# One stage in place of two: the attention layer's norm and its projections

## What was changed

`norm_stage` is removed (layer 1's attention was its only user) and its work is done inside `attention_project_stage`. Loads are issued in the order: four latent tiles of x, gain, scale and shift of the latents, weight slice 0; two context tiles, their scale and shift; weight slice 1, rope, rot, and the other slices. ScalarE squares all six tiles, with one square root for the latents and one for the context, ahead of any copy. TensorE transposes the four latent tiles, starts the query products, and transposes the two context tiles ahead of products 2 and 4. The value weights share their buffer with x, scale and shift.

```diff
-                    norm_stage(k, x2, 1, ins["norm_mix_g"][1], 0, 1, NT, hT, False)
-                    k.end_stage()
-                    attention_project_stage(k, hT, qT, kT, v)
+                    attention_project_stage(k, x2, hT, qT, kT, v)
...
-        wv = sb("ap_wv", [P, 2, KD * BANK])
+        rows = sb("ap_rows", [P, 12 * D])
+        x, sq, g = rows[:, 0:NT * D].rearrange("p (t c) -> p t c", t=NT), rows[:, NT * D:(NT + 1) * D], rows[:, (NT + 1) * D:(NT + 2) * D]
+        sh, sc = (rows[:, n * D:(n + 2) * D].rearrange("p (r c) -> p r c", r=2) for n in (8, 10))
+        wv = rows[:, 0:2 * KD * BANK].rearrange("p (n c) -> p n c", n=2)
...
+        parts = ((0, LAT), (LAT, NT))
...
         def _(sp):
-            for m in range(NM):
+            for r, (a, b) in enumerate(parts):
+                for t in range(a, b):
+                    sp.dma_start(x[:, t, :], src[t]).then_inc(x_in[t], 16)
+                if r == 0:
+                    sp.dma_start(g, ins["norm_mix_g"][1].partition_broadcast(P)).then_inc(g_in, 16)
+                for dst, at in ((sc, 1), (sh, 0)):
+                    sp.dma_start(dst[:, r, :], k.mods[1, r, at * D:(at + 1) * D].partition_broadcast(P)).then_inc(mod_in[r], 16)
+                if r == 0:
+                    sp.dma_start(w[:, 0, :], ins["w_qk"][0]).then_inc(w_in[0], 16)
+            for m in range(1, NM):
...
-                if m == 0:
+                if m == 1:
                     sp.dma_start(rope[:], ins["rope"]).then_inc(small_in, 16)
                     sp.dma_start(rot[:], ins["rot"]).then_inc(small_in, 16)
+            sp.wait_ge(turned, NT)
             for n in range(2):
                 sp.dma_start(wv[:, n, :], ins["w_v"][n]).then_inc(wv_in, 16)
...
+            def turn(t):
+                pe.wait_ge(h_ready, t + 1)
+                if t >= 2:
+                    pe.wait_ge(copied, t - 1 if t < LAT else t)
+                at = ((4 + 2 * (t % 2)) if t < LAT else 6) * BANK
+                for kt in range(KD):
+                    mm = nc.tensor.transpose(k.flat[:, at + kt * P:at + (kt + 1) * P], x[:, t, kt * P:(kt + 1) * P], k.ident[:])
+                mm.then_inc(turned, 1)
+
+            for t in range(LAT):
+                turn(t)
+            pe.wait_ge(copied, LAT)
             pe.wait_ge(small_in, 32)
             for m in range(NM + 1):
+                if m in (2, 4):
+                    turn(LAT + m // 2 - 1)
+                if m == AH:
+                    pe.wait_ge(copied, NT)
...
         def _(act):
+            def copy_turned(t):
+                act.wait_ge(turned, t + 1)
+                at = (4 + 2 * (t % 2)) if t < LAT else 6
+                nc.scalar.activation(hT[:, :, t * P:(t + 1) * P], k.flat[:, at * BANK:(at + 2) * BANK].rearrange("p (k c) -> p k c", k=KD),
+                                     ACT.Copy).then_inc(copied, 1)
+
+            for r, (a, b) in enumerate(parts):
+                for t in range(a, b):
+                    act.wait_ge(x_in[t], 16)
+                    if t:
+                        act.wait_ge(squared, t)
+                    nc.scalar.activation(sq, x[:, t, :], ACT.Square, accum_out=ss[:, t:t + 1]).then_inc(squared, 1)
+                act.wait_ge(var, r + 1)
+                nc.scalar.activation(sd[:, a:b], sd[:, a:b], ACT.Sqrt).then_inc(root, 1)
+            for t in range(LAT):
+                copy_turned(t)
             for m in range(NM):
+                if m in (2, 4):
+                    copy_turned(LAT + m // 2 - 1)
...
         def _(dve):
+            def find_scales(r):
+                a, b = parts[r]
+                dve.wait_ge(squared, b)
+                V.tensor_scalar(sd[:, a:b], ss[:, a:b], 1.0 / D, EPS, ALU.mult, ALU.add).then_inc(var, 1)
+                dve.wait_ge(mod_in[r], 32)
+                V.scalar_tensor_tensor(out=sc[:, r, :], in0=sc[:, r, :], scalar=1.0, in1=g, op0=ALU.add, op1=ALU.mult).then_inc(sc_ready, 1)
+                dve.wait_ge(root, r + 1)
+                V.reciprocal(inv[:, a:b], sd[:, a:b]).then_inc(inv_ready, 1)
+
+            def norm(t):
+                r = t // LAT
+                dve.wait_ge(sc_ready, r + 1)
+                dve.wait_ge(inv_ready, r + 1)
+                V.scalar_tensor_tensor(out=x[:, t, :], in0=x[:, t, :], scalar=inv[:, t:t + 1], in1=sc[:, r, :], op0=ALU.mult, op1=ALU.mult).then_inc(
+                    scaled, 1)
+                dve.wait_ge(scaled, t + 1)
+                V.tensor_tensor(x[:, t, :], x[:, t, :], sh[:, r, :], ALU.add).then_inc(h_ready, 1)
+
+            dve.wait_ge(g_in, 16)
+            find_scales(0)
+            for t in range(LAT):
+                norm(t)
+            find_scales(1)
+            for t in range(LAT, NT):
+                norm(t)
             dve.wait_ge(small_in, 32)
             for m in range(NM):
```

More of the change, by code:

```diff
@@ L227, in _ @@
                 V.tensor_tensor(x[:, t, :], x[:, t, :], sh[:, r, :], ALU.add).then_inc(h_ready, 1)
[L230 to L330, removed]
@@ L1571, in _, with attention_project_stage @@
                 final_scale(tiles - 1)
-def attention_project_stage(k, hT, qT, kT, v):
+def attention_project_stage(k, src, hT, qT, kT, v):
     nc, ins = k.nc, k.ins
@@ L1580, in attention_project_stage @@
         w = sb("ap_w", [P, RW, KD * P])
-        wv = sb("ap_wv", [P, 2, KD * BANK])
+        rows = sb("ap_rows", [P, 12 * D])
+        x, sq, g = rows[:, 0:NT * D].rearrange("p (t c) -> p t c", t=NT), rows[:, NT * D:(NT + 1) * D], rows[:, (NT + 1) * D:(NT + 2) * D]
+        sh, sc = (rows[:, n * D:(n + 2) * D].rearrange("p (r c) -> p r c", r=2) for n in (8, 10))
+        wv = rows[:, 0:2 * KD * BANK].rearrange("p (n c) -> p n c", n=2)
+        ss, sd, inv = sb("n_ss", [P, NT]), sb("n_sd", [P, NT]), sb("n_inv", [P, NT])
+        x_in, g_in, mod_in = [k.sem(f"n_x_in{t}") for t in range(NT)], k.sem("n_g_in"), [k.sem(f"n_mod_in{r}") for r in range(2)]
+        squared, var, root, inv_ready, sc_ready = k.sem("n_squared"), k.sem("n_var"), k.sem("n_root"), k.sem("n_inv_ready"), k.sem("n_sc_ready")
+        scaled, h_ready, turned, copied = k.sem("n_scaled"), k.sem("n_h_ready"), k.sem("n_turned"), k.sem("n_copied")
         rope = sb("ap_rope", [P, 2, TL])
@@ L1655, in _ @@
         def _(dve):
+            V = nc.vector
+            def find_scales(r):
[21 more added lines that the diff above has]
+                norm(t)
             dve.wait_ge(small_in, 32)
```

## The computation

```python
def rmsnorm(x, g):
    y = x * lax.rsqrt(jnp.mean(x * x, axis=-1, keepdims=True) + EPS)
    return y * g
def modulate(x, g, shift, scale):
    return rmsnorm(x, g) * (1.0 + scale) + shift
...
h  = modulate(x,   norm_mix_g[i], sh1,  sc1)     # 512 latent tokens
hc = modulate(ctx, norm_mix_g[i], csh1, csc1)    # 256 context tokens
q, k, v = jnp.split(h @ qkv_w, [1024, 2048], axis=-1)    # the same for hc
q_l, k_l = apply_rope(q_l, cos, sin), apply_rope(k_l, cos, sin)
k_all = jnp.concatenate([k_c, k_l], axis=3)
v_all = jnp.concatenate([v_c, v_l], axis=2)
o_lat = diff_attend(q_l, k_all, v_all, lam)      # context queries are not needed in the last layer
```

## The kernel as it stood

| | us |
|---|---|
| time, median of 3 runs | 4911.37 (4910.77 to 4919.15) |
| the profiled execution's own time | 4919.25 |
| its span in the profile | 4917.3 |
| TensorE busy in the span | 4257.0 (87%) |
| VectorE busy | 2835.7 (58%) |
| ScalarE busy | 1871.4 (38%) |
| norm stage, first load issued to last copy ended | 3064.12 to 3098.43 |
| query and key products, first to last start | 3104.4 to 3256.0 |
| value products, first to last start | 3258.9 to 3340.9 |

### One profiled run, no edit

The page is one execution under the profiler, slowest core; times in us unless marked ns, Lnnn a source line. Parts: engine busy times, 40 slices in busy tenths (PEclk is TensorE's granted clock), DMA queues, the critical chain, the costliest instruction groups (busy, mean ns, idle before and its releaser), DMA issues. The chain is left out here.

```text
span 4917.3 us, 44145 instructions
## 1 busy us (share of the span) xinstructions
PE 4257.0 (87%) x13470; PEld 2086.9 (42%) x13470; DVE 2835.7 (58%) x6686; ACT 1871.4 (38%) x5303; POOL 1595.8 (32%) x1414
## 2 busy tenths in 40 slices
PE   6999799978888888888888886899888888888887
PEld 4665366433433333333333332455543333333332
DVE  3330299226666666666666664215656666666665
ACT  2110265014444444444444443104434444444443
POOL 0000176004444444434344442000034444444443
PEclk8999999989999999999999999899999999999999
DMA  5542000449999999999999998210289999999998
GB/s 215 194 159 96 24 1 1 163 157 420 420 420 419 419 415 414 418 413 416 417 408 419 412 414 356 91 43 2 107 334 421 421 415 421 419 413 420 417 420 353
DMA packets 218108, 1512.88 MB, mean 308 GB/s; under 512 B 25400, under 2 KB 26360, under 8 KB 47248
## 3 DMA queue, kind: packets, MB, share of 16 engines
q0 software_dynamic: 184320, 1342.26, 66.1%
q1 hardware_dynamic: 33552, 167.81, 8.9%
HBM read 1494.15 MB, written 15.83 MB: 307 GB/s over the span
## 5 line engine op out<-in xcount | busy, mean ns | idle before, releaser
L1166 PE MATMUL ps<-pe_ring,pe_diag 128*128 128x512 f32 x3072 | 1497.6, 624 | 289.5 <-ACT pe_diag L1267 284.5
L1435 DVE CUSTOM_DVE_ANT_0 pe_ring<-pe_ring,pe_h 128x1024 f32<-128x1024 f32 x768 | 941.3, 1226 | 648.9 <-DMA pe_ring<-in_peer_uv,pe_ids 648.7
L1119 POOL DMA_INDIRECT pe_ring<-in_peer_uv,pe_ids x768 | 829.6, 1080 | 1357.5 <-PE ps L1166 1058.3
L1166 PE MATMUL ps<-held,pe_diag 128*128 128x512 f32 x2048 | 995.4, 623 | 188.4 <-ACT pe_diag L1267 186.4
L1166 PEld LDWEIGHTS ps<-pe_ring,pe_diag 128*128 128x128 f32 x3072 | 558.2, 195 | 1135.4 <-ACT pe_diag L1267 638.9
L1119 POOL DMA_INDIRECT held<-in_peer_uv,pe_ids x512 | 558.5, 1091 | 1290.4 <-PE ps L1166 692.7
L1259 ACT ACTIVATE pe_act<-pe_dot 128x1 f32<-128x1 f32 x1280 | 259.5, 203 | 1706.1 <-DVE pe_dot L1435 1704.1
L1435 DVE CUSTOM_DVE_ANT_0 held<-held,pe_h 128x1024 f32<-128x1024 f32 x512 | 627.6, 1226 | 425.6 <-DMA held<-in_peer_uv,pe_ids 425.6
L1166 PEld LDWEIGHTS ps<-held,pe_diag 128*128 128x128 f32 x2048 | 372.5, 195 | 751.0 <-ACT pe_diag L1267 415.2
L1267 ACT ACTIVATE pe_diag<-ident,pe_weight 128x128 f32<-128x128 f32 x1280 | 513.8, 401 | 42.0
L1263 ACT ACTIVATE pe_weight<-pe_act,pe_gates 128x1 f32<-128x1 f32 x1280 | 377.0, 295 | 46.4
(11 more groups left out here) (227 smaller groups left out, 4183.4 us busy)
## 6 DMA issues: line engine op xcount, KB each, us to landing
ip_wz<-in_ada_w SPq DMA_DIRECT2D x20, 2048.0 KB, 8.2
y<-in_w_xbc SPq DMA_DIRECT2D x24, 512.0 KB, 5.0
pe_ring<-in_peer_uv,pe_ids POOLq DMA_INDIRECT x768, 15.4
ada_w<-in_ada_w SPq DMA_DIRECT2D x4, 2048.0 KB, 13.6
ip_wz<-in_w_z SPq DMA_DIRECT2D x4, 2048.0 KB, 7.8
so_w<-in_ssd_out_w SPq DMA_DIRECT2D x4, 2048.0 KB, 18.5
pe_wq<-in_peer_q_w SPq DMA_DIRECT2D x8, 1024.0 KB, 19.2
ap_w<-in_w_qk SPq DMA_DIRECT2D x16, 512.0 KB, 3.5
```

The source lines that it names most:

```text
L1119: pool.indirect_dma_start(out=ring[:, n % SLOTS, :], out_offset=None, in_=ins[f"peer_uv{layer}"], in_offset=bass.IndirectOffsetOnAxis(ap=i ...
L1166: mm = nc.tensor.matmul(k.ps[:, 3 + 2 * (t % 2) + b, :], diag[:, n % NDIAG, :], ring[:, n % SLOTS, D + b * BANK:D + (b + 1) * BANK], start ...
L1435: V.tensor_tensor_reduce(out=ring[:, n % SLOTS, 0:D], in0=ring[:, n % SLOTS, 0:D], in1=h[:, t % 2, :], scale=1.0, scalar=0.0, op0=ALU.mult ...
```

## Measured

About level: a run takes 0.2% less time than it did.

| | before | after |
|---|---|---|
| time, median of 20 runs, us | 4919.12 (4910.18 to 4923.27) | 4910.07 (4900.64 to 4913.97) |
| ratio, 95% interval | | 0.998 (0.9973 to 0.9986) |
| the profiled execution: time / span, us | 4919.25 / 4917.3 | 4905.55 / 4903.8 |
| first load of the norm to first query product | 40.33 | 30.50 |
| first load of the norm to first load of the attend stage | 278.73 | 269.88 |

A forecast was written before the change was run, and what follows sets the result against it. The prediction took the kernel to be bound by a chain (load, norm, transposes, copies, barrier, first weight load), not a busy engine. Earlier start 9.7, less transposes 2.3, plus clock 1.5, made 8.9 us: 4902.5 us, range 4899.0 to 4906.5.

The forecast's parts named there:

- The forecast gain, 8.9 us: Whole change, at the norm and query products of layer 1's attention: net 9.7 - 2.3 + 1.5 = 8.9 us, all on the end.
- The early loads: Norm stage: weights, rope and rot issued there, there by about 3086 (7.9 MB at about 400 GB/s), so barrier and load no longer count.
- The start of the products: First query product: waits for only four copies, the fourth ending at about 3094.7, so it starts 9.7 us earlier.
- Scale and shift of the latents: Norm's loads: land behind three more tiles of x, some 3 us later than 3073.37; the first copy stays near 3089.
- The two context transposes among the products: TensorE, among the query products: estimated 1.1 us each at full clock, so 2.3 us comes back as cost.
- The clock: First query products: ran at a granted clock of 0.50 after the idle gap; without the gap about 1.5 us back.
- The forecast of 4902.5 us: Whole kernel after the change: 4902.5 us, range 4899.0 to 4906.5; chance 0.36 of faster by over 0.2%, 0.60 within 0.2%.
- the second source: Start of the query products: they need only four copies; counted within the 9.7 us earlier start, not sized alone.

## Looking back

### Why the prediction was right about the gain and wrong about the time

"The stage" is here the stretch that was changed, from the first load of x for the norm to the first load of the attend stage behind the projections: 278.73 us in the trace before and 269.88 in the trace after. "The dt products" are 96 narrow products of TensorE in layer 0, some 2.7 ms ahead of the stage and the same in both kernels; in some runs they were altered, made twice as wide and rid of the 0.96 us of idle time ahead of them, and the clock did not fall in them.

**The main cause of the gain: the loads of the weights, rope and rot are issued during the norm instead of behind a barrier.** With only these loads moved, both stages and the barrier kept, the stage took 270.98 us, 7.74 less than in the same kernel without the move (278.72). With the whole change but these loads issued only after the fourth copy it took 274.84 us, 4.96 more than with the whole change. So the loads are worth 5.0 to 7.7 us, depending on what else stands in the kernel. Moved alone they pay twice. The products started 4.89 us earlier, and the first 32 of them took 13.97 us instead of 16.81, as the granted clock was 1.00 during their first six microseconds and not 0.50 to 0.54. With the whole change the second part is small: the idle time ahead of the products fell from 7.08 to 1.11 us, but the clock was still at 0.50 when they started.

The Trainium skill, page "TensorE: Matmul & The Clock Gate", section "HAM oscillation — how this bites in real kernels", describes how a wait for a DMA makes the next burst of matmuls start at the low clock. The trace before agrees: 0.50 after an idle time of 7.08 us that the load of rot ended.

**The forecast gain, 8.9 us, is what the stage gained: 8.85 us.** That it fits to 0.05 us is partly luck, as two of its terms missed by over half a microsecond in opposite directions; in the pair of traces with altered dt products the stage gained 8.08 us. Term by term, in the first pair:

- The early loads were to be there some 22 us after the first load, so that they no longer count. No data moved from 24.55 us until the products started, and the fourth copy, for which they wait, ended at 30.44 us.
- The start of the products was to come 9.7 us earlier, with the first copy about a microsecond earlier and the fourth ending 30.6 us after the first load. It came 9.83 us earlier; the first copy started 1.2 us earlier and the fourth ended at 30.44 us.
- Scale and shift of the latents were to land 3 us later without delaying the first copy. They were used 3.8 us later. The first tile's scaling started 1.0 us later (14.46 us after the first load against 13.49), and VectorE made that up with 2.46 us a tile instead of 2.8.
- The two context transposes among the products were put at 2.3 us, from four tiles in 6.29 us read as a time at half the clock; the clock had reached 0.76 in the last 3 us of that. They took 0.87 us each, 1.74 together.
- The clock was to give back 1.5 us, since the idle gap ahead of the products would be gone. What is left for it is 8.85 - 9.83 + 1.74 = 0.76 us, half of that. Between waits for copies TensorE was busy for only 3.65 of the 5.9 us ahead of the products, and the clock stayed at 0.50 until some microseconds into them.

**The step that failed is the number that the gain was taken from.** The prediction subtracted 8.9 from 4911.37 us, the median of three runs, and gave a range of 7.5 us around the result. Those runs were 4910.77, 4911.37 and 4919.15, and the profiled execution had taken 4919.25: two levels stood in the table, and the lower one was taken for the kernel. Of 20 runs of before, 8 lay at 4910.2 to 4912.4 us, 1 at 4916.9 and 11 at 4919.1 to 4923.3, and their median is 4919.12. From that, 8.9 less is 4910.2; measured was 4910.07, outside the range up to 4906.5. The forecast of 4902.5 us is where the lower group of the kernel after lies, 9 runs of 20 with a median of 4902.07; the other 11 lie at 4910.0 to 4914.0.

**What decides the level is shown: TensorE's clock during the dt products.** In four profiles with these products unaltered they took 18.88, 18.68 and 18.42 us with the clock fallen to 0.50, and 10.93 us with it at 1.00. From the first of them to the first write of the scan's weights it was 214.0 us in the profile before (377.3 to 591.3) and 204.2 us in the profile after (379.2 to 583.4), 9.7 us apart; over all eight profiles it was 214.0 to 214.2 us in the three with the fallen clock and 203.5 to 204.2 in the five without. With these products made twice as wide and the 0.96 us of idle time ahead of them removed, all 30 runs of four kernels stayed near the lower level, the kernel before within 4904.9 to 4912.6 us and the kernel after within 4899.1 to 4903.9, where half or more of the unaltered runs lay some 10 us higher. The difference of these two is 7.9 us by medians, 8.1 by the stage.

**What was credited wrongly.** The prediction named as the second source that products need only four of the six copies. Transposing and copying all six tiles first made the stage no longer: 269.16 us where the whole change took 269.88, and with altered dt products 269.23 where it took 270.64 (4899.98 and 4900.69 us by the medians). The products then start some 2.5 to 3 us later, but at the full clock and with no transposes among them. So a late start at the full clock and an early start at half of it came out about even. What the merge adds to the early loads is 270.98 - 269.23 = 1.75 us, one trace each with all six tiles transposed first. The barrier is the smaller part of it: with the norm in its new order the last copy ends 1.17 us earlier (33.42 us after the first load against 34.59), and the first product follows it after 0.05 us instead of 0.80.

### What to carry to other kernels

At a boundary between stages, look first at what the next stage's first instruction waits for, and issue that load one stage earlier; here six loads issued one stage earlier gave 7.7 us, where the merge of the two stages gave 8 to 9. Before sizing an overlap on TensorE, read the granted clock at the start of the work: here 2.5 to 3 us of earlier start were lost again, as the products then began at half the clock. And where a handful of runs of one kernel differ by more than the effect, find the stretch that differs between two traces before forecasting an absolute time.

### What the runs showed of the hardware

- TensorE's clock can fall while the profile shows the engine busy. After 512-column products at 1.00 and 0.96 us of idle time, a run of 96 64-column products went to 0.50 in three of four profiles, 2 to 3 us into the run, and that cost some 9.7 us of the execution; in the fourth, with the same instructions, it did not. Whether the idle time or the narrowness is needed for it was not tried separately, and why one execution has it and the next does not stays open.
- 96 products of 128 columns took 10.88 us and of 64 columns 10.93 us, both at the full clock: the doubled width cost nothing.
- Transposes on TensorE can bring the clock up. With 32 of them nearly back to back and no other work of the engine, it was at 0.73 over the first three tiles and at 1.00 for the fourth and for the products behind them.
- How long the first products run slowly differs between executions: at a clock of 0.50 at their start, the first 32 took 15.88 and 16.25 us (3082.73 to 3098.98) in traces of two kernels with the same stage, and 13.97 to 14.00 us where the clock was at 1.00 from the start. The Trainium skill, page "TensorE: Matmul & The Clock Gate", section "What's actually happening", says that the number of slow matmuls after a start varies from run to run of one kernel; the two traces are in line with that.
